# Up projections of 256 tokens: one product takes both halves of a row; the half sums are copied and added ahead of the convolution

## The chip, the cores and the metric

The kernel runs on one core of one Trainium2 chip. The metric is the device time of one execution in microseconds (us). The median of three runs is given; a profiled execution has its own time beside it.

## The reference

Two transformer blocks run over 256 tokens of width 1024 (the first also carries 256 context tokens). Each ends its mixers with a gated feed-forward part whose up projection is convolved over time with three taps:

```python
def depthwise_conv3(u, w, b):
    up = jnp.pad(u, ((0, 0), (1, 1), (0, 0)))
    return up[:, :-2] * w[0] + up[:, 1:-1] * w[1] + up[:, 2:] * w[2] + b

def conv_ffn(h, w_up, conv_w, conv_b, w_down):
    u = depthwise_conv3(h @ w_up, conv_w, conv_b)
    a, g = jnp.split(u, 2, axis=-1)
    return (jax.nn.silu(g) * a) @ w_down
```

There are three such parts. The first (f0) has 512 tokens (context and input); the second (f1, of the first block's second layer) and the third (f2, of the second block) have the 256 input tokens alone. f2 stands behind a plain norm: `f = rms_norm(h, ffn_norm_g) @ w_up`, then the same convolution, silu and product. The inner width is 2816, so 22 tiles of 128 rows for each of the two halves.

## The kernel before

**Numbers in two parts.** Matrix products are made in a 4-byte format that keeps fewer bits than float32. So every operand is held as a high part (rounded) and a low part (what the rounding left), and a product is three products: high weight by high row, high weight by low row, low weight by high row, added in one PSUM bank.

**The stream of weights.** All weights come through one stream of slots of 128x1024 float32 (512 KB). SyncE loads a slot into `raw` (eight buffers). ScalarE rounds it into `whi` (`hi_slot`, L369, a ring of four), GpSimd subtracts and writes `wlo` (`lo_slot`, L374), and TensorE uses both and counts `slot_used`. `whi` of slot n+4 can be made only when slot n is used.

**An up projection (f1, f2).** One slot is one tile of 128 output rows: eight steps k of 128 inputs. `column_tile` (L387 in `slot_products`) makes 8x2 products of 256 columns with the high weight and then 8 with the low weight, all into columns 0 to 255 of PSUM bank j%4. Only these wait for the low weight. The slots alternate between the two halves of the inner width, so a pair q of slots (2q, 2q+1: even and odd below) gives one hidden tile. There are 44 slots; the first two are made by `first_tiles` together with the norm before, the other 42 by `up_tile`, of which 40 in a hardware loop of five turns.

**What follows each pair.** Each engine goes through its own queue in order.
- ScalarE (`up_pair` in `ffn_act`): `u` = middle tap and bias of the even tile (L829), `hi_slot` of the slot four ahead (L369), the same two for the odd tile, then silu (L835) once both tiles have all taps, then the high part of the hidden tile (L838, `hid`) once VectorE has multiplied.
- VectorE (`ffn_dve`): two outer taps of each tile (L880, then L883, which also signals that the bank is free, `f1_free` or `f2_free`), the product of both halves (L891), and the low part of the hidden tile (L897, signals `pair`). In f2 every tile is first multiplied in PSUM by the norm's root (`scaled`, L873), and the product of pair q-1 stands between the two `scaled` of pair q (`scaled_pair`). In f1 pair q is finished before pair q+1 begins.
- TensorE waits for `free` of the tile four back before it writes a bank.

**The down projection (dn1, dn2)** of the same stages already uses `joined_products`: the hidden tile's high and low part lie side by side, one product of 512 columns with the high weight gives both half sums in one bank (L407), one of 256 columns with the low weight is added to the first half (L408); `join_residual` adds the two half sums to the residual. Its first two slots need hidden tiles 0 to 15; the third needs all 22.

## Time and profile before

| | us |
|---|---|
| median of three runs | 1292.85 |
| lowest, highest | 1292.79, 1293.17 |
| the profiled execution | 1292.37 |
| its span in the trace | 1290.1 |
| up projection f1 in the trace (from its start to the first product of dn1) | about 814 to 935 |
| up projection f2 (likewise) | about 1110 to 1229 |

All that is read from the trace is measured within the span; 2.3 us of the profiled execution lie around it. A row of a timeline has the start of an instruction, its length, engine, line and what it writes and reads; lengths of neighbours on an engine overlap by some 0.1 us, so distances between starts are what counts. "Chain" below is a sequence of instructions on several engines in which each is released by the one before.

### The profile page before, as it was taken

What the parts mean: (1) busy time and instruction counts of PE and PEld (TensorE: products, weight loads), DVE (VectorE), ACT (ScalarE), POOL (GpSimd) and SP (SyncE); (2) the same over time, 40 slices, a digit from 0 to 9 for tenths busy, and PEclk for the clock granted to TensorE, in tenths of its full rate; (3) what the DMA queues carried; (4) which work ended last, traced back from release to release, by engine and by line L of the source; (5) the groups of instructions that cost most, each with busy time, mean ns of one, the idle gap of its engine ahead of it and who ended that gap; (6) DMA issues with size and microseconds to landing.
All of it is one profiled execution on the core that took longest, in us unless ns stands there. A gap on an engine that the chain in (4) does not pass through costs nothing.

```text
span 1290.1 us, 21238 instructions
## 1 busy us (share of the span) xinstructions
PE 1254.8 (97%) x7656; PEld 1070.1 (83%) x7656; DVE 597.9 (46%) x1081; ACT 716.8 (56%) x1096; POOL 715.8 (55%) x335
## 2 busy tenths in 40 slices
PE   5999999999999999999998999999999999999999
PEld 1688668788888888888777658899999987999998
DVE  3424672237444444201167464555543585666621
ACT  3572356336544454322277554777775667877752
POOL 0442234353444444454445033688899874988897
PEclk8999999999999999999999999999999999999999
DMA  9523753741332233533623334555566540655664
GB/s 360 203 97 104 277 198 132 286 168 68 108 103 98 98 103 109 228 114 127 223 86 115 117 144 154 197 197 195 196 212 200 180 144 34 217 198 192 198 208 129
DMA packets 60129, 210.11 MB, mean 163 GB/s; under 512 B 6432, under 2 KB 9760, under 8 KB 59936
## 3 DMA queue, kind: packets, MB, share of 16 engines
q1 hardware_dynamic: 59632, 207.52, 46.7%
q10 hardware_dynamic: 432, 1.70, 0.3%
q8 instruction: 43, 0.70, 0.2%
q14 instruction: 22, 0.18, 0.1%
HBM read 208.15 MB, written 1.05 MB: 162 GB/s over the span
## 4 chain that ended last, share of the span: by engine, by line
PE 73%; POOL 12%; issue 6%; DVE 4%; ACT 2%; DMA 2%; SPq 1%; POOLq 0%; DVEq 0%; ACTq 0%
PE ps L387 52%; POOL wlo L374 12%; PE ps L407 3%; PE ps L525 2%; DMA raw<-wstream 2%; PE ps L408 1%; PE ps L1626 1%; PE ps L1605 1%; PE ps L1221 1%; PE ps L453 1%; PE ps L1209 1%; SPq L347 1%; PE ps L435 1%; PE ps L445 1%; ACT whi L369 1%
## 5 line engine op out<-in xcount | busy, mean ns | idle before, releaser
L374 POOL TENSOR_TENSOR wlo<-raw,whi 128x1024 fp32r<-128x1024 f32 x291 | 687.8, 2383 | 499.9 <-ACT whi L369 499.6
L369 ACT ACTIVATE whi<-raw 128x1024 fp32r<-128x1024 f32 x291 | 306.5, 1056 | 188.2 <-PE ps L387 94.2
L387 PE MATMUL ps<-Hhi_,whi 128*128 128x256 f32 (+1 forms) x1336 | 379.8, 314 | 0.1
L387 PE MATMUL ps<-Hlo_,whi 128*128 128x256 f32 (+1 forms) x1336 | 376.3, 311 | 0.0
L387 PEld LDWEIGHTS ps<-Hhi_,whi 128*128 128x128 f32 x1336 | 255.1, 191 | 16.5 <-issue 4.1
L387 PEld LDWEIGHTS ps<-Hlo_,whi 128*128 128x128 f32 x1336 | 255.1, 191 | 13.6 <-issue 1.4
L387 PE MATMUL ps<-Hhi_,wlo 128*128 128x256 f32 (+1 forms) x1336 | 224.9, 311 | 0.3 <-POOL wlo L374 0.3
L387 PEld LDWEIGHTS ps<-Hhi_,wlo 128*128 128x128 f32 x1336 | 193.8, 191 | 12.9 <-POOL wlo L374 0.5
L829 ACT ACTIVATE u<-ps,par 128x256 f32<-128x256 f32 (+1 forms) x132 | 82.6, 626 | 82.7 <-PE ps L387 78.2
L407 PE MATMUL ps<-hid,whi 128*128 128x512 f32 x352 | 115.8, 383 | 0.2 <-DVE hid L897 0.2
L880 DVE SCALAR_TENSOR_TENSOR u<-ps,par,u 128x255 f32<-128x255 f32 (+1 forms) x132 | 73.2, 555 | 80.8 <-ACT u L829 80.1
L408 PE MATMUL ps<-hid,wlo 128*128 128x256 f32 x352 | 95.9, 273 | 0.0
L883 DVE SCALAR_TENSOR_TENSOR u<-ps,par,u 128x255 f32<-128x255 f32 (+1 forms) x132 | 75.5, 572 | 17.8 <-DVE u L880 0.5
L1007 DVE SCALAR_TENSOR_TENSOR XT<-ps,ada,XT 128x256 f32<-128x256 f32 x40 | 17.9, 480 | 137.9 <-PE ps L387 135.3
L407 PEld LDWEIGHTS ps<-hid,whi 128*128 128x128 f32 x352 | 66.5, 189 | 9.6 <-DVE hid L897 0.5
L408 PEld LDWEIGHTS ps<-hid,wlo 128*128 128x128 f32 x352 | 67.6, 192 | 0.0
L387 PE MATMUL ps<-hidhi,whi 128*128 128x512 f32 x176 | 66.9, 380 | 0.0
L387 PE MATMUL ps<-hidlo,whi 128*128 128x512 f32 x176 | 66.7, 379 | 0.0
L525 PE MATMUL ps<-raw,cs 128*32 128x512 f32 x304 | 44.0, 636 | 13.9 <-DMA raw<-wstream 13.8
L835 ACT ACTIVATE ps<-u 128x256 f32<-128x256 f32 (+1 forms) x66 | 30.3, 460 | 48.0 <-DVE u L883 47.6
L891 DVE TENSOR_TENSOR ps<-ps,u 128x256 f32<-128x256 f32 (+1 forms) x66 | 34.4, 521 | 32.6 <-ACT ps L835 32.5
L838 ACT ACTIVATE hid<-ps 128x256 f32 (+1 forms) x44 | 28.1, 639 | 26.2 <-DVE ps L891 26.2
(349 smaller groups left out, 1787.6 us busy)
## 6 DMA issues: line engine op xcount, KB each, us to landing
raw<-wstream SPq DMA_DIRECT2D x367, 512.0 KB, 3.5
Haside_lo<-wstream SPq DMA_DIRECT2D x8, 512.0 KB, 6.4
Haside_hi<-wstream SPq DMA_DIRECT2D x8, 512.0 KB, 9.5
Paside<-wstream SPq DMA_DIRECT2D x4, 512.0 KB, 5.3
XT<-x_t SPq DMA_DIRECT2D x1, 1024.0 KB, 10.4
XT<-ctx_t SPq DMA_DIRECT2D x1, 1024.0 KB, 12.6
memx<-mem_t ACTq DMA_DIRECT2D x1, 1024.0 KB, 5.6
out_t<-XT SPq DMA_DIRECT2D x1, 640.0 KB, 6.4
```

The lines of the kernel that those rows point to most:

```text
L369: nc.scalar.activation(whi[:, n % RING, :], raw[:, r % RAWS, :], ACT.Copy).then_inc(S["hi_ready"], 1)
L374: nc.gpsimd.tensor_tensor(wlo[:, r, :], raw[:, r, :], whi[:, n % RING, :].bitcast(F32), ALU.subtract).then_inc(S["lo_ready"], 1)
L387: mm = nc.tensor.matmul(o, a, b, start=start, stop=stop)
L407: nc.tensor.matmul(ps[:, bank, :], high[:, c], rows(k0 + k), start=start and k == 0, stop=False)
L408: mm = nc.tensor.matmul(ps[:, bank, 0:T], low[:, c], xhi(k0 + k), start=False, stop=stop and k == kn_ - 1)
L525: mm = nc.tensor.matmul(ps[32 * g:32 * g + 32, MOD_BANK[batch], :], cs[:, k, 6 - 2 * v:38 - 2 * v], rows[:, 512 * (k % 2):512 * (k % 2) + ...
L829: nc.scalar.activation(acc[:, j % 4, :], ps[:, j % 4, 0:ntok], ACT.Identity, scale=pdyn(f"cw{f}_1", i * 8 + j), bias=pdyn(f"cb{f}", i * 8 ...
L835: nc.scalar.activation(ps[:, HID_BANK, 0:ntok], acc[:, (2 * q + 1) % 4, :], ACT.Silu).then_inc(S[f"{t}_s"], 1)
L838: nc.scalar.activation(hid_row(hi, q, i), in_turn(ps[:, HID_BANK, 0:ntok]), ACT.Copy).then_inc(S[f"{t}_hi"], 1)
L880: nc.vector.scalar_tensor_tensor(seg(acc, 1, T), seg(tile, 0, T - 1), pdyn(f"cw{f}_0", i * 8 + j), seg(acc, 1, T), ALU.mult, ALU.add).then ...
L883: nc.vector.scalar_tensor_tensor(seg(acc, 0, T - 1), seg(tile, 1, T), pdyn(f"cw{f}_2", i * 8 + j), seg(acc, 0, T - 1), ALU.mult, ALU.add). ...
L891: nc.vector.tensor_tensor(hf, hf, uu[:, 2 * q % 4, :], ALU.mult).then_inc(S[f"{t}_hf"], 1)
```

## The change

- The 256-token rows keep their high and low part side by side: in place of `Nhi` and `Nlo` (one tensor for high, one for low) there are `Na` and `Nb`, each with 512 columns per k: high in columns 0 to 255, low behind it. All readers and writers of these rows follow; the instructions and their shapes stay.
- The 42 later up tiles of f1 and of f2 are made by `joined_products`: 8 products of 512 columns and 8 of 256. Columns 0 to 255 of the bank then hold one half sum, 256 to 511 the other. The two first tiles of a stage stay as they were.
- f1: VectorE copies the second half sum of each such tile to SBUF (`half_sums`, two buffers) and adds it to the first in PSUM. Only then ScalarE makes `u`. The product of pair q-1 moves between the two tiles of pair q, its low part behind them.
- f2: ScalarE makes the copy and, right behind it, the `hi_slot` of the slot four ahead; VectorE adds, then multiplies by the norm's root; then ScalarE makes `u`.
- `joined_products` waits for the high and the low weight ahead of its first product.

```diff
             def up_tile(j, i):
 
                 pe.wait_ge(S[f"{t}_free"], i * 8 + j + 1)
-                column_tile(pe, s0 + j, j % 4, xhi, xlo, ntok, i)
+                if ntok == TT:
+                    column_tile(pe, s0 + j, j % 4, xhi, xlo, ntok, i)
+                else:
+                    joined_products(pe, s0 + j, i, j % 4, 0, KD, lambda k: rows[:, k], xhi, True, True)
...
                 for j in (2 * q, 2 * q + 1):
+                    joined = f and (j >= 4 or q == 1)
                     if f == 2:
-                        act.wait_ge(S["f2_r"], i * 8 + j + 1)
+                        if joined:
+                            act.wait_ge(S["slot_used"], i * 8 + used(s0 + j))
+                            nc.scalar.activation(half_sums(j), ps[:, j % 4, T:TT], ACT.Copy).then_inc(S["f_c"], 1)
+                            hi_slot(act, s0 + RING + j, i)
+                        act.wait_ge(S["f_r"], 4 * FF_T - 4 + 2 * (i * 8 + j + 1))
+                    elif joined:
+                        act.wait_ge(S["f_r"], 2 * (i * 8 + j - 1))
                     else:
                         act.wait_ge(S["slot_used"], i * 8 + used(s0 + j))
                     nc.scalar.activation(acc[:, j % 4, :], ps[:, j % 4, 0:ntok], ACT.Identity,
                                          scale=pdyn(f"cw{f}_1", i * 8 + j), bias=pdyn(f"cb{f}", i * 8 + j)).then_inc(S[f"{t}_u"], 1)
-                    hi_slot(act, s0 + RING + j, i)
+                    if f < 2 or not joined:
+                        hi_slot(act, s0 + RING + j, i)
...
+            def joined(j, i):
+
+                tile = ps[:, j % 4, 0:T]
+                dve.wait_ge(S["slot_used"], i * 8 + used(s0 + j))
+                nc.vector.tensor_copy(half_sums(j), ps[:, j % 4, T:TT]).then_inc(S["f_r"], 1)
+                dve.wait_ge(S["f_r"], 2 * (i * 8 + j - 2) + 1)
+                nc.vector.tensor_tensor(tile, tile, half_sums(j), ALU.add).then_inc(S["f_r"], 1)
+
             def scaled(j, i):
 
-                dve.wait_ge(S["slot_used"], i * 8 + used(s0 + j))
-                tile = ps[:, j % 4, 0:ntok]
-                nc.vector.tensor_tensor(tile, tile, rstd[:, T:TT], ALU.mult).then_inc(S["f2_r"], 1)
+                tile = ps[:, j % 4, 0:T]
+                first = isinstance(i, int) and j < 2
+                if first:
+                    dve.wait_ge(S["slot_used"], used(s0 + j))
+                else:
+                    dve.wait_ge(S["f_c"], i * 8 + j - 1)
+                    nc.vector.tensor_tensor(tile, tile, half_sums(j), ALU.add).then_inc(S["f_r"], 1)
+                    dve.wait_ge(S["f_r"], 4 * FF_T - 4 + 2 * (i * 8 + j) + 1)
+                nc.vector.tensor_tensor(tile, tile, rstd[:, T:TT], ALU.mult).then_inc(S["f_r"], 2 if first else 1)
...
-            def scaled_pair(q, i):
-
-                scaled(2 * q, i)
-                product(q - 1, i)
-                scaled(2 * q + 1, i)
+            def joined_pair(q, i):
+
+                ready = scaled if f == 2 else joined
+                if f == 2:
+                    product(q - 1, i)
+                ready(2 * q, i)
+                if f == 1:
+                    product(q - 1, i)
+                    ready(2 * q + 1, i)
                 product_low(q - 1, i)
+                if f == 2:
+                    ready(2 * q + 1, i)
                 taps(q, i)
```

ScalarE in f2, pair 1 (the last pair ahead of the hardware loop, whose body has the same order), from the silu of pair 0 to the silu of pair 1. Before (L829 is `u`, L369 the high part of a weight slot, L835 silu, L838 the high part of the hidden tile):

```order
L835 ACTIVATE ps<-u 128x256 [waits f2_pair,f2_free]
L838 ACTIVATE hid<-ps 128x128x2 [waits f2_hf]
L829 ACTIVATE u<-ps,par 128x256 [waits f2_r,f2_pair]
L369 ACTIVATE whi<-raw 128x1024 [waits slot_used,raw_in1]
L829 ACTIVATE u<-ps,par 128x256 [waits f2_r]
L369 ACTIVATE whi<-raw 128x1024 [waits slot_used,raw_in2]
L835 ACTIVATE ps<-u 128x256 [waits f2_pair,f2_free]
```

The same stretch now (L838 is the copy into `rstd` or `modrow`, L845 `u`, L852 silu, L855 the high part of the hidden tile):

```order
L852 ACTIVATE ps<-u 128x256 [waits f2_pair,f2_free]
L855 ACTIVATE hid<-ps 128x128x2 [waits f2_hf]
L838 ACTIVATE rstd<-ps 128x256 [waits slot_used,f2_pair]
L369 ACTIVATE whi<-raw 128x1024 [waits slot_used,raw_in1]
L845 ACTIVATE u<-ps,par 128x256 [waits f_r]
L838 ACTIVATE modrow<-ps 128x256 [waits slot_used]
L369 ACTIVATE whi<-raw 128x1024 [waits slot_used,raw_in2]
L845 ACTIVATE u<-ps,par 128x256 [waits f_r]
L852 ACTIVATE ps<-u 128x256 [waits f2_pair,f2_free]
```

Both copies stand behind the hidden tile of the pair before, and the odd tile's copy behind the even tile's `u`.

VectorE in f2, the same pair, before:

```order
L873 TENSOR_TENSOR ps<-ps,rstd 128x256 [waits slot_used]
L891 TENSOR_TENSOR ps<-ps,u 128x256 [waits f2_s,f2_free]
L873 TENSOR_TENSOR ps<-ps,rstd 128x256 [waits slot_used]
L897 TENSOR_TENSOR hid<-ps,hid 128x128x2 [waits f2_hi]
L880 SCALAR_TENSOR_TENSOR u<-ps,par,u 128x255 [waits f2_u]
L883 SCALAR_TENSOR_TENSOR u<-ps,par,u 128x255 [waits f2_c1]
L880 SCALAR_TENSOR_TENSOR u<-ps,par,u 128x255 [waits f2_u]
L883 SCALAR_TENSOR_TENSOR u<-ps,par,u 128x255 [waits f2_c1]
```

and now (L922 product, L902 add, L904 multiplication by the root, L928 low part of the hidden tile, L911 and L914 the taps):

```order
L922 TENSOR_TENSOR ps<-ps,u 128x256 [waits f2_s,f2_free]
L902 TENSOR_TENSOR ps<-ps,rstd 128x256 [waits f_c]
L904 TENSOR_TENSOR ps<-ps,rstd 128x256 [waits f_r]
L928 TENSOR_TENSOR hid<-ps,hid 128x128x2 [waits f2_hi]
L902 TENSOR_TENSOR ps<-ps,modrow 128x256 [waits f_c]
L904 TENSOR_TENSOR ps<-ps,rstd 128x256 [waits f_r]
L911 SCALAR_TENSOR_TENSOR u<-ps,par,u 128x255 [waits f2_u]
L914 SCALAR_TENSOR_TENSOR u<-ps,par,u 128x255 [waits f2_c1]
L911 SCALAR_TENSOR_TENSOR u<-ps,par,u 128x255 [waits f2_u]
L914 SCALAR_TENSOR_TENSOR u<-ps,par,u 128x255 [waits f2_c1]
```

What waited for TensorE (`slot_used`) now waits for ScalarE's copy (`f_c`), and two adds have come in.

VectorE in f1, pair 1, now (L890 copy, L892 add; before, L897 followed L891 directly and the taps followed L897, with no copy and no add):

```order
L890 COPY rstd<-ps 128x256 [waits slot_used]
L892 TENSOR_TENSOR ps<-ps,rstd 128x256 [waits f_r]
L922 TENSOR_TENSOR ps<-ps,u 128x256 [waits f1_s,f1_free]
L890 COPY modrow<-ps 128x256 [waits slot_used]
L892 TENSOR_TENSOR ps<-ps,modrow 128x256 [waits f_r]
L928 TENSOR_TENSOR hid<-ps,hid 128x128x2 [waits f1_hi]
L911 SCALAR_TENSOR_TENSOR u<-ps,par,u 128x255 [waits f1_u]
```

Here the copy waits for TensorE alone, and VectorE does both it and the add.

## Rows read from the trace of the kernel before

**Rows 1.** The costliest group of GpSimd: line, shapes, count, busy us, mean ns, idle before.
```profile
L374 POOL TENSOR_TENSOR wlo<-raw,whi 128x1024 fp32r<-128x1024 f32 x291 | 687.8, 2383 | 499.9 <-ACT whi L369 499.6
```

**Rows 2.** Busy time of each engine in the middle of f1, TensorE's granted clock, DMA.
```profile
838.00:944.00 106.00, 106.00 (x925) 105.27 (x925) 55.73 (x118) 77.13 (x121) 92.39 (x40) 1.00 0.59 197
```

**Rows 3.** The chain that ended last, in order of time: f2's later 42 tiles.
```profile
1116.25 112.57 PE ps L387 x1008
```

**Rows 4.** TensorE in dn1, timeline: two products of 512 columns, eight k apart.
```profile
969.67 0.38 PE L407 MATMUL ps<-hid,whi 128*128 128x512 f32 x1
...
972.29 0.38 PE L407 MATMUL ps<-hid,whi 128*128 128x512 f32 x1
```

**Rows 5.** VectorE in f2, timeline of somewhat more than one pair.
```profile
1161.59 0.48 DVE L883 SCALAR_TENSOR_TENSOR u<-ps,par,u 128x255 f32<-128x255 f32 x1
1161.99 0.42 DVE L873 TENSOR_TENSOR ps<-ps,rstd 128x256 f32<-128x256 f32 x1
1162.61 0.43 DVE L891 TENSOR_TENSOR ps<-ps,u 128x256 f32<-128x256 f32 x1 [0.20 <-ACT ps L835]
1164.53 0.43 DVE L873 TENSOR_TENSOR ps<-ps,rstd 128x256 f32<-128x256 f32 x1 [1.49 <-PE ps L387]
1164.87 0.62 DVE L897 TENSOR_TENSOR hid<-ps,hid 128x256 f32 x1
1165.34 0.45 DVE L880 SCALAR_TENSOR_TENSOR u<-ps,par,u 128x255 f32<-128x255 f32 x1
...
1166.33 0.47 DVE L880 SCALAR_TENSOR_TENSOR u<-ps,par,u 128x255 f32<-128x255 f32 x1
1166.95 0.48 DVE L883 SCALAR_TENSOR_TENSOR u<-ps,par,u 128x255 f32<-128x255 f32 x1
```

**Rows 6.** ScalarE in f2, timeline of the same pair.
```profile
1162.18 0.39 ACT L835 ACTIVATE ps<-u 128x256 f32<-128x256 f32 x1 [0.89 <-DVE u L883]
1163.17 0.64 ACT L838 ACTIVATE hid<-ps 128x256 f32 x1 [0.60 <-DVE ps L891]
1163.60 0.53 ACT L829 ACTIVATE u<-ps,par 128x256 f32<-128x256 f32 x1
1164.02 1.05 ACT L369 ACTIVATE whi<-raw 128x1024 fp32r<-128x1024 f32 x1
1165.14 0.56 ACT L829 ACTIVATE u<-ps,par 128x256 f32<-128x256 f32 x1
```

**Rows 7.** ScalarE in f1, timeline: `u` of an odd tile.
```profile
881.60 0.56 ACT L829 ACTIVATE u<-ps,par 128x256 f32<-128x256 f32 x1 [0.53 <-PE ps L387]
```

**Rows 8.** VectorE in f1, timeline: the tap that this `u` released.
```profile
882.30 0.48 DVE L880 SCALAR_TENSOR_TENSOR u<-ps,par,u 128x255 f32<-128x255 f32 x1 [0.68 <-ACT u L829]
```

**Rows 9.** VectorE in f2, timeline: last tap of pair 0, of pair 1, of pair 21.
```profile
1119.30 0.48 DVE L883 SCALAR_TENSOR_TENSOR u<-ps,par,u 128x255 f32<-128x255 f32 x1
...
1123.86 0.48 DVE L883 SCALAR_TENSOR_TENSOR u<-ps,par,u 128x255 f32<-128x255 f32 x1
...
1231.27 0.48 DVE L883 SCALAR_TENSOR_TENSOR u<-ps,par,u 128x255 f32<-128x255 f32 x1
```

**Rows 10.** TensorE, timeline: first product of the third slot of dn2.
```profile
1234.28 0.48 PE L407 MATMUL ps<-hid,whi 128*128 128x512 f32 x1 [0.23 <-DVE hid L897]
```

**Rows 11.** VectorE behind f1, timeline: last tap; then a copy and an add depending on it.
```profile
936.53 0.48 DVE L883 SCALAR_TENSOR_TENSOR u<-ps,par,u 128x255 f32<-128x255 f32 x1
...
941.49 0.42 DVE L981 COPY rstd<-ps 128x256 f32<-128x256 f32 x1 [1.94 <-ACT ps L962]
942.02 0.42 DVE L984 TENSOR_TENSOR rstd<-ps,rstd 128x256 f32<-128x256 f32 x1
```

**Rows 12.** TensorE, timeline: first product of the third slot of dn1.
```profile
940.09 0.38 PE L407 MATMUL ps<-hid,whi 128*128 128x512 f32 x1
```

**Rows 13.** TensorE in two stretches of 7 us between f0 and f1: busy, clock, DMA.
```profile
656.00:663.00 7.00, 5.51 (x24) 1.00 0.61 225
...
684.00:691.00 7.00, 7.00 (x41) 0.76 0.23 75
```

More of the change, by code:

```diff
@@ L225, in build @@
         Fhi, Flo = (x[:, 0:KD * TT].rearrange("p (k t) -> p k t", t=TT) for x in (Hhi_, Hlo_))
-        Nhi, Nlo = (woven(x[:, 48:48 + KD * TT]) for x in (Hhi_, Hlo_))
+        Na, Nb = (woven(x[:, 48:48 + KD * TT]) for x in (Hhi_, Hlo_))
         with ExitStack() as same:
@@ L763, in norm_dve, with half_sums @@
             low(len(items) - 1)
+        def half_sums(j):
+            return (rstd[:, 0:T], modrow[:, 0:T])[j % 2]
         def hid_row(x, q, i=0):
@@ L771, in ffn_pe @@
             s0, t = START[f"up{f}"], f"f{f}"
-            xhi, xlo = H(0, TT) if ntok == TT else N(T, T)
+            rows = {1: Na, 2: Nb}.get(f)
+            xhi, xlo = H(0, TT) if ntok == TT else N(rows)
             firsts = 3 if ntok == TT else 2
@@ L920, in ffn_dve @@
                 taps(0, 0)
-                scaled_pair(1, 0)
+            if ntok == T:
+                if f == 1:
+                    taps(0, 0)
+                joined_pair(1, 0)
                 with dve.Fori(0, 5) as i:
                     for q in range(2, 6):
-                        scaled_pair(q, i)
+                        joined_pair(q, i)
                 product(5, 4)
@@ L1054, in after_residual @@
                     nc.scalar.activation(XT[:, m, T:TT], y, ACT.Copy)
-                    nc.scalar.activation(Nhi[:, m, P:T], in_turn(y), ACT.Copy, scale=pc("g_sffn", m)).then_inc(S["n_hi"], 1)
+                    nc.scalar.activation(Nb[:, m, 0:P], in_turn(y), ACT.Copy, scale=pc("g_sffn", m)).then_inc(S["n_hi"], 1)
             for m in range(KD):
@@ L1071, in after_square @@
                     dve.wait_ge(S["n_hi"], NORM_FIRST["sffn"] + m + 1)
-                    nc.vector.scalar_tensor_tensor(Nlo[:, m, P:T], in_turn(ps[:, banks[m], 0:T]), pc("g_sffn", m), Nhi[:, m, P:T].bitcast(F32),
+                    nc.vector.scalar_tensor_tensor(Nb[:, m, P:T], in_turn(ps[:, banks[m], 0:T]), pc("g_sffn", m), Nb[:, m, 0:P].bitcast(F32),
                                                    ALU.mult, ALU.subtract).then_inc(S["n_lo"], 1)
@@ L1637, in out_part @@
                     o, n, c = ps[:, tile, 0:T], (mo + tile) % RING, slice(h * P, (h + 1) * P)
-                    nc.tensor.matmul(o, whi[:, n, c], Nhi[:, h, 0:P], start=h == 0, stop=False)
-                    nc.tensor.matmul(o, whi[:, n, c], Nlo[:, h, 0:P], start=False, stop=False)
-                    mm = nc.tensor.matmul(o, wlo[:, RAW_OF[mo + tile] % RAWS, c], Nhi[:, h, 0:P], start=False, stop=h == MH - 1)
+                    nc.tensor.matmul(o, whi[:, n, c], Nb[:, h, 0:P], start=h == 0, stop=False)
+                    nc.tensor.matmul(o, whi[:, n, c], Nb[:, h, P:T], start=False, stop=False)
+                    mm = nc.tensor.matmul(o, wlo[:, RAW_OF[mo + tile] % RAWS, c], Nb[:, h, 0:P], start=False, stop=h == MH - 1)
                     if h == MH - 1:
@@ L1669, in mla_pe @@
                 pe.wait_ge(S["mo_x"], m + 1)
-                column_tile(pe, mo + m, m % 4, *N(0, T), T)
+                column_tile(pe, mo + m, m % 4, *N(Nb), T)
         def mla_act(act):
@@ L1872, in sec_pe @@
         def sec_pe(pe):
-            xhi, xlo = N(T, T)
+            xhi, xlo = N(Nb)
             mhi, mlo = memhi, memlo
@@ L1962, in sec_pe @@
                         o = ps[:, (1, 4)[tt], :]
-                        a, b = (x[:, k, P:T, tt] for x in (Nhi, Nlo))
+                        a, b = Nb[:, k, 0:P, tt], Nb[:, k, P:T, tt]
                         his.append((o, k2 * 512, 512, False, a, k == 0, False))
@@ L1993, in out_part @@
                             last = final and n == n1 - 1
-                            nc.tensor.matmul(o, whi[:, r, c], Nhi[:, k, 0:P], start=n == 0, stop=False)
-                            nc.tensor.matmul(o, whi[:, r, c], Nlo[:, k, 0:P], start=False, stop=False)
-                            mm = nc.tensor.matmul(o, wlo[:, q, c], Nhi[:, k, 0:P], start=False, stop=last)
+                            nc.tensor.matmul(o, whi[:, r, c], Na[:, k, 0:P], start=n == 0, stop=False)
+                            nc.tensor.matmul(o, whi[:, r, c], Na[:, k, P:T], start=False, stop=False)
+                            mm = nc.tensor.matmul(o, wlo[:, q, c], Na[:, k, 0:P], start=False, stop=last)
                             if last:
@@ L2126, in out_high @@
                 act.wait_ge(S["b_o"], n + 1)
-                nc.scalar.activation(Nhi[:, mixed(n), 0:P], in_turn(ps[:, 7, 0:T]), ACT.Copy).then_inc(S["b_ohi"], 1)
+                nc.scalar.activation(Na[:, mixed(n), 0:P], in_turn(ps[:, 7, 0:T]), ACT.Copy).then_inc(S["b_ohi"], 1)
             nc.scalar.preload_act_table(ACT.Sigmoid)
@@ L2186, in conv_silu @@
                 act.wait_ge(S["s_cs"], 2)
-                nc.scalar.activation(Nhi[:, 4:6, 0:P], ps[:, 6, :].rearrange("p (k i a) -> p k i a", k=2, a=2), ACT.Copy).then_inc(S["s_chi"], 1)
+                nc.scalar.activation(Na[:, 4:6, 0:P], ps[:, 6, :].rearrange("p (k i a) -> p k i a", k=2, a=2), ACT.Copy).then_inc(S["s_chi"], 1)
             turned(0)
@@ L2368, in norms @@
                 "mix0": (full, [(S["amod"], 2)], TT, am_(0, 0), ada_col(0, 0), first_rows(Fhi), first_rows(Flo)),
-                "ffn0": (full, [(S["amod"], 4)], TT, am_(0, 1), ada_col(0, 3), *dsts[TT]),
-                "mix1": (full, [(S["amod"], 5)], TT, am_(1, 0), ada_col(1, 0), *dsts[TT]),
-                "ffn1": (half, [(S["amod"], 6)], T, am1(1, 1), ad1(1, 3), *dsts[T]),
-                "smix": (half, [], T, g("g_smix"), None, *dsts[T]),
+                "ffn0": (full, [(S["amod"], 4)], TT, am_(0, 1), ada_col(0, 3), *dsts),
+                "mix1": (full, [(S["amod"], 5)], TT, am_(1, 0), ada_col(1, 0), *dsts),
+                "ffn1": (half, [(S["amod"], 6)], T, am1(1, 1), ad1(1, 3), *N(Na)),
+                "smix": (half, [], T, g("g_smix"), None, *N(Nb)),
             }
```

20 lines of the change are left out of this document (10 added, 10 removed).

## The prediction

> **What bounds the kernel now.** I read the windows of each engine first, then the chain that ended last, then the timelines of single pairs, since the change is worth only what the up stages f1 and f2 let through. In the middle of f1 TensorE is busy all 106.00 us at full clock [rows 2]; in f2 the chain runs on TensorE without a break over all 42 later tiles [rows 3]. So in both stages TensorE ends last. 1008 products in 112.57 us are 0.1117 us each; a tile of 24 takes 2.680 us, a pair of tiles 5.36. GpSimd is close behind: 2.38 us a slot [rows 1], so 0.30 us of air. What the reader has to see next is the second limit, one that no busy share shows: a chain through ScalarE and VectorE that closes on itself once a pair, because the hidden tile of pair q-1 stands in ScalarE's queue ahead of all work for pair q. Its steps are in rows 5 to 8.
>
> **That chain before, in f2.** From the last tap of a pair (L883, odd tile): to silu 0.59 (1161.59 to 1162.18), to the product 0.43 (to 1162.61), to the hidden tile's high part 0.56 (to 1163.17), to `u` of the next even tile 0.43 (to 1163.60) [rows 5, 6]: 2.01 us. Then `u` to `whi` 0.42, `whi` to the odd `u` about 1.05 (its length) [rows 6], odd `u` to its first tap 0.70 (881.60 to 882.30) [rows 7, 8], first to second tap 0.62 (1166.33 to 1166.95) [rows 5]. Sum 4.80 us, under 5.36, so TensorE hides it. Once it is seen running nearly free: between the last taps of pairs 0 and 1, 4.56 us [rows 9]; that pair stands ahead of the hardware loop, where the waits use no registers.
>
> **TensorE's part of the change.** A joined tile is 8 products of 512 and 8 of 256 columns. dn1 has just this form: eight k take 2.62 us (969.67 to 972.29) [rows 4]. Saved per tile: 2.680 - 2.620 = 0.060 us; 42 tiles in each stage, so 2.5 us in f1 and 2.5 in f2, 5.0 in all, if TensorE remains the bound. The columns streamed are the same 768 per k; only eight starts and weight loads per tile fall away, and so the gain is small. At 2.62 a slot GpSimd's 2.38 still fits. By the Trainium skill ("TensorE: Matmul & The Clock Gate", Back-to-back issue gap: N columns at 2.4 GHz plus about 2.5 ns) a tile goes from 2.620 to 2.600 us, and the saving would be an estimated 1.7 us in all; the trace of dn1 against f2 shows 0.060 a tile, and I go by the trace.
>
> The new wait for the low weight ahead of a tile, where only its last third needed it, costs nothing while GpSimd runs ahead. In f1 `whi` of the slot four ahead comes later than before (below), by my sum about 3.2 us behind the end of the even tile; with 1.06 of `whi` and 2.38 of `wlo` the weight is ready at 6.7, and TensorE wants it three tiles on, at 7.86.
>
> **f1: the chain after.** VectorE now does copy and add. Steps from the last tap: to the even copy 0.40 (as 1161.59 to 1161.99) [rows 5]; copy to its add 0.57 (0.53 for such a pair outside the loop [rows 11]; in the loop a dependent step costs 0.15 over its length [rows 5], so 0.42 + 0.15); add to product 0.34 (1164.53 to 1164.87) [rows 5]. That is 1.31, later than silu (1.02), so it counts. Then hidden tile 0.56, even `u` 0.43, `whi` 0.42, odd `u` 1.05, first tap 0.70, second tap 0.62. Sum 5.09 us. TensorE needs 2 x 2.62 = 5.24. So it remains the bound, by 0.15 us a pair, and f1 keeps its 2.5 us. VectorE's own work in a pair, by starts, is 2 x (0.57 + 0.34) + 0.34 + 0.48 + 0.60 + 0.40 + 0.62 + 0.40 = 4.66 us; not the bound either. Banks: an even tile's last tap comes some 5 us after its end, TensorE wants the bank at 7.86.
>
> At f1's end something is given back. The third slot of dn1 needs the last hidden tile. Before, it started at 940.09, two slots of 2.62 after the last up tile (934.85), unbroken; the last tap came 1.68 after that end [rows 11, 12]. In f2, where VectorE does one step per tile first, the last tap comes at 1166.95, 2.50 after the tile's end (0.08 ahead of 1164.53) [rows 5]; f1 now has one dependent step more, 3.07. From last tap to the third slot of dn2 it is 1234.28 - 1231.27 = 3.01 [rows 9, 10]. So the third slot can start at 6.08, where TensorE is ready at 5.24: a wait of about 0.85 us. f1 nets -2.5 + 0.85 = -1.7 us.
>
> **f2: the chain after.** Here the copy stands on ScalarE, behind the hidden tile, and VectorE's add and multiplication stand between it and `u`; then the odd copy stands behind the even `u`, so that both tiles go through this one after the other. The steps:
> - last tap to silu, product, hidden tile, next on ScalarE (now the even copy): 2.01, as before.
> - copy to add 0.43 (no row shows this copy; silu, 0.39 long and also waited for by VectorE, gives it: 1162.18 to 1162.61 [rows 5, 6]; the copy of 0.42 on VectorE [rows 11] says the same size), add to multiplication 0.57, multiplication to `u` 0.61 (1164.53 to 1165.14) [rows 5, 6]: 1.61, total 3.62. `whi`, put in this gap, is hidden: 0.42 + 1.05 is less.
> - `u` to the odd copy 0.42: 4.04. Copy, add, multiplication 1.00: 5.04.
> - multiplication to the even taps 0.40, from there to the odd tile's first tap 0.99 (1165.34 to 1166.33) [rows 5]: 6.43 (through `u` it would be 0.61 + 0.70 = 1.31, less). Second tap 0.62: 7.05 us.
>
> So a pair takes 7.05 us, where TensorE needs 5.24. TensorE writes at most four banks ahead, so it falls into this step and idles 1.8 us a pair. What is late next is dn2: its third slot waits for the last hidden tile, as it does already [rows 10]. The time there follows the last tap of pair 21. Before it came at 1231.27; after: 1119.30 + (4.56 + 7.05 - 4.80 = 6.81) for pair 1 + 20 x 7.05 = 1267.1. Delay +35.8 us, and dn2 behind it runs at TensorE's pace as before, so it all reaches the end. The 2.5 us that TensorE saves in f2 vanish in its waits.
>
> **Sum.** 1292.37 - 1.7 + 35.8 = 1326.5 us for the profiled execution; the median of the runs stands 0.5 above it, so **1327 us**, 2.6% slower. Everything else in the change (`Na`, `Nb`) has the same instructions and costs nothing; nothing but addresses moves.
>
> Bounds of the unknown prices. The list gave 4.80 where the free pair showed 4.56 [rows 9]; scaled alike, a pair costs 6.70, and f2 gives 6.70 x 20 - 107.4 + 1.9 = +28.5; with f1's full -2.5: 1318. Upwards, 0.1 us more for each of the five or six new hops (register waits) is 7.6 a pair and +47 us in f2: 1338.
>
> **Rivals.**
> 1. f1's chain becomes the bound too. Its air is 0.15 us against some twelve hops; 0.05 us more on each gives 5.65 a pair, 0.29 over the 5.36 of before, 21 pairs: +6 in place of -1.7, so 1334 us. For it: the thinness of the margin. Against: the free pair was faster than the list.
> 2. TensorE's clock falls in f2. It would idle 1.8 of 7.05 us, busy 74%. At 1.2 GHz a pair takes 10.5 us; if ten pairs ran so, +34 more: 1361. For it: the clock has been granted at 0.76 behind a stretch of waits; against: 5.51 busy of 7 us kept 1.00 [rows 13], about the same share. The Trainium skill (same page, A second HAM failure mode) tells of kernels whose clock oscillates when TensorE idles briefly between groups as it cycles through PSUM banks; the first row just named speaks against it here.
> 3. The other side: f2 stays bound by TensorE, and the change is faster. The mechanism: if ScalarE and VectorE took the new steps in time that now is idle, the loop would stay under 5.24 us and both stages would save their 2.5 us less the 0.85: 1292.85 - 4.2 = 1288.7. It decides at 5.24 us a pair; my sum is 1.8 above, and the order of ScalarE's queue (both copies behind the hidden tile) leaves no way to overlap them. The two tiles' extra hops alone (2 x 1.0 us of copy and add to multiplication) would have to shrink to nothing.
> 4. A tie would need the f2 loop at 5.4 to 5.5; nothing in the rows sits there.
>
> **How the numbers follow.** Main case 0.72; rival 1 0.19; rival 2 0.04; rival 3 0.03; tie 0.02. A measurement of this kernel can tell about 0.2%, 2.6 us, from no change. Slower by more: 0.95; within: 0.02; faster: 0.03. The range takes the main case with its bounds and rival 1: 1315 to 1341.
>
> **What would show it.** In the profile after: f2's last taps 7.0 us apart instead of 5.36, VectorE's add (L902) waiting for ScalarE's copy (L838), TensorE waiting in f2 for VectorE's tap L914, about 1.8 us a pair; TensorE's share of the span down. In f1 pairs at 5.24 us with VectorE's copy (L890) waiting for TensorE, joined products 0.327 us per k, and a wait of about 0.85 us at the third slot of dn1. Wrong if f2's pairs stand at 5.24 to 5.4 us, or if `whi` or `wlo` is what TensorE waits for.

## Result: 1326.2 us, and the profile after

| | before | changed |
|---|---|---|
| median of the runs beside each other | 1292.89 us (4 runs, 1292.79 to 1293.17) | 1326.20 us (4 runs, 1325.30 to 1327.59) |
| ratio, 95% interval | | 1.0254 (1.0242 to 1.0266) |
| profiled execution, span | 1292.37, 1290.1 us | 1325.30, 1323.0 us |

The change makes the kernel slower by 2.5%. The forecast was 1327 us in a range of 1315 to 1341. The total is near, yet some terms of its sum were off in opposite directions and partly cancel.

First the page's costliest groups. GpSimd's group has the same size as in [rows 1], only its idle time has grown from 499.9 to 533.5 us. New is the group of f2's joined products, with 23.6 us of idle time ahead of it, put down to VectorE's tap L914.

```profile
L374 POOL TENSOR_TENSOR wlo<-raw,whi 128x1024 fp32r<-128x1024 f32 x291 | 687.0, 2378 | 533.5 <-ACT whi L369 533.3
...
L407 PE MATMUL ps<-Hlo_,whi 128*128 128x512 f32 x336 | 112.4, 386 | 23.6 <-DVE u L914 23.5
```

TensorE's waits from 1110 to 1290 us of the changed kernel (who waited for whom: us in total, times, longest) say how often. Before, this stretch held one wait, of 0.2 us, for the hidden tile.

```profile
PE ps L407 <- DVE u L914: 23.5, 17, 1.4
PE ps L407 <- DVE hid L928: 5.2, 1, 5.2
PE ps L407 <- POOL wlo L374: 0.8, 1, 0.8
```

The tap is waited for once a pair, 1.4 us each (23.5 / 17); by the pairs' own time TensorE has 1.6 us a pair to spare (6.86 - 5.24), where the forecast had 1.8. Then there is one large wait where dn2 needs the last hidden tile, and 0.8 us once for `wlo`, the wait that the change moved to the head of a tile. So the weights aren't the bound here.

**One pair of f2.** VectorE's timeline of the changed kernel, from one pair's last tap to the next one's (start us, length, line, tile, idle before and releaser):

```profile
1179.98 0.48 DVE L914 SCALAR_TENSOR_TENSOR u<-ps,par,u 128x255 f32<-128x255 f32 x1
...
1181.00 0.43 DVE L922 TENSOR_TENSOR ps<-ps,u 128x256 f32<-128x256 f32 x1 [0.53 <-ACT ps L852]
...
1182.44 0.43 DVE L902 TENSOR_TENSOR ps<-ps,rstd 128x256 f32<-128x256 f32 x1 [1.00 <-ACT rstd L838]
1182.91 0.43 DVE L904 TENSOR_TENSOR ps<-ps,rstd 128x256 f32<-128x256 f32 x1
...
1184.40 0.43 DVE L902 TENSOR_TENSOR ps<-ps,modrow 128x256 f32<-128x256 f32 x1 [0.54 <-ACT modrow L838]
1184.86 0.43 DVE L904 TENSOR_TENSOR ps<-ps,rstd 128x256 f32<-128x256 f32 x1
...
1186.84 0.48 DVE L914 SCALAR_TENSOR_TENSOR u<-ps,par,u 128x255 f32<-128x255 f32 x1
```

ScalarE's timeline of the same pair. `rstd` and `modrow` under L838 are the copies of the even and the odd tile's second half.

```profile
1180.58 0.39 ACT L852 ACTIVATE ps<-u 128x256 f32<-128x256 f32 x1 [1.40 <-DVE u L914]
1181.56 0.63 ACT L855 ACTIVATE hid<-ps 128x256 f32 x1 [0.60 <-DVE ps L922]
1181.98 0.42 ACT L838 ACTIVATE rstd<-ps 128x256 f32<-128x256 f32 x1
1182.30 1.04 ACT L369 ACTIVATE whi<-raw 128x1024 fp32r<-128x1024 f32 x1
1183.53 0.56 ACT L845 ACTIVATE u<-ps,par 128x256 f32<-128x256 f32 x1 [0.18 <-DVE ps L904]
1183.99 0.37 ACT L838 ACTIVATE modrow<-ps 128x256 f32<-128x256 f32 x1
```

Read together, the two engines hand over to each other without a break: silu +0.60, product +0.42, hidden tile +0.56, even copy +0.42, add +0.46, multiplication +0.47, `u` +0.62, odd copy +0.46, add +0.41, multiplication +0.46, the taps up to the last +1.98. The sum is 6.86 us, one pair. TensorE isn't in that circle; neither is GpSimd.

**Stage by stage**, from VectorE's last taps and TensorE's slots:

| stretch | before | after | difference |
|---|---|---|---|
| start to last tap of f1's pair 0 | 824.56 | 825.20 | +0.64 |
| from there to the third slot of dn1 | 115.53 | 113.85 | -1.68 |
| from there to the last tap of f2's pair 0 | 179.21 | 179.86 | +0.65 |
| from there to the last tap of pair 21 | 111.97 | 143.36 | +31.39 |
| from there to the third slot of dn2 | 3.01 | 2.96 | -0.05 |
| from there to dn2's end | 52.70 | 54.57 | +1.87 |

They add up to 32.8 us of the 32.9 between the spans. The first, +0.64, arises ahead of the first changed instruction; over the executions profiled for this text that tap stands anywhere from 823.8 to 827.1 us (827.05 in experiment 3, 826.17 in experiment 2), so it is variation between executions.

f1 keeps TensorE as its bound. VectorE's timeline there: last taps 5.24 us apart, and the odd tile's copy waits for TensorE.

```profile
873.18 0.48 DVE L914 SCALAR_TENSOR_TENSOR u<-ps,par,u 128x255 f32<-128x255 f32 x1
...
875.54 0.42 DVE L890 COPY modrow<-ps 128x256 f32<-128x256 f32 x1 [0.63 <-PE ps L408]
...
878.42 0.48 DVE L914 SCALAR_TENSOR_TENSOR u<-ps,par,u 128x255 f32<-128x255 f32 x1
```

**Behind f1**, in dn1, 0.65 us of the 1.68 are lost again. TensorE's timeline shows the third slot and, 28 k later, a product over VectorE's sums of the context's squares, which stands in TensorE's queue behind the second output tile:

```profile
939.05 0.48 PE L407 MATMUL ps<-hid,whi 128*128 128x512 f32 x1 [0.67 <-DVE hid L928]
...
948.72 0.70 PE L822 MATMUL ps<-rstd,con 128*128 128x256 f32 x2 [0.24 <-DVE rstd L1024]
```

Before, the same product started without a wait, 9.17 us behind the third slot (949.26 - 940.09, [rows 12]); now it is 9.67:

```profile
949.26 0.60 PE L813 MATMUL ps<-rstd,con 128*128 128x256 f32 x2
```

The third slot has moved forward by 1.04 us, VectorE's last sums, on which the product waits, by only 0.40 (from 948.12 to 947.72). That is 0.50 of the 0.65. Another 0.10 is the first product of the third slot, which takes 0.48 behind its wait and 0.38 without one.

**Behind f2** there is a loss that the forecast doesn't have. TensorE's timeline at the third slot of dn2, the counterpart of [rows 10]:

```profile
1265.23 0.79 PE L407 MATMUL ps<-hid,whi 128*128 128x512 f32 x1 [5.23 <-DVE hid L928]
...
1266.02 0.63 PE L407 MATMUL ps<-hid,whi 128*128 128x512 f32 x1
...
1269.16 0.38 PE L407 MATMUL ps<-hid,whi 128*128 128x512 f32 x1
...
1269.49 0.38 PE L407 MATMUL ps<-hid,whi 128*128 128x512 f32 x1
```

And the windows around it (stretch, its length, TensorE, weight load, VectorE, ScalarE, GpSimd busy, granted clock, DMA share, GB/s), with one of f2's middle first:

```profile
1130.00:1250.00 120.00, 96.38 (x565) 84.68 (x564) 77.87 (x176) 78.18 (x139) 83.02 (x36) 1.00 0.48 157
...
1260.00:1265.00 5.00, 0.00 (x0) 0.00 (x0) 3.30 (x8) 2.77 (x5) 3.53 (x2) 0.73 0.37 126
1265.00:1270.00 5.00, 4.77 (x17) 4.18 (x18) 0.77 (x3) 1.90 (x3) 4.54 (x2) 0.59 0.00 0
1270.00:1275.00 5.00, 5.00 (x32) 4.58 (x32) 0.25 (x1) 1.89 (x3) 4.32 (x3) 1.00 0.68 209
```

In 5.23 us without work TensorE's granted clock falls to the lower of its two levels (1.2 GHz). The first six k take 0.65 us each ((1269.16 - 1265.23) / 6) in place of 0.33, which is 1.9 us too much, and that is the +1.87 of the table. In f2's middle the clock stayed at 1.00 although TensorE was busy for only 96.38 of 120 us.

### The profile page after: what moved, and what is told of

Its sections match the earlier page's. It is cut to its first block, busy times and chain, and to the rows that moved or that the text cites. A ratio compares the mean times of both kernels' runs of the same rounds, so it can differ in the third digit from the quotient of the medians.

```text
span 1323.0 us, 20253 instructions
## 1 busy us (share of the span) xinstructions
PE 1258.4 (95%) x6984; PEld 1048.9 (79%) x6984; DVE 647.0 (49%) x1207; ACT 730.0 (55%) x1138; POOL 715.0 (54%) x335
## 4 chain that ended last, share of the span: by engine, by line
PE 62%; POOL 19%; issue 10%; DVE 4%; ACT 3%; DMA 2%; POOLq 0%; SPq 0%; ACTq 0%; DVEq 0%
PE ps L387 41%; POOL wlo L374 18%; PE ps L407 3%; PE ps L526 2%; DMA raw<-wstream 2%; PE ps L408 1%; PE ps L1666 1%; PE ps L1645 1%; PE ps L1261 1%; PE ps L1249 1%; PE ps L454 1%; ACT whi L369 1%; PE ps L436 1%; PE ps L446 1%; PE ps L1229 1%
## 5 line engine op out<-in xcount | busy, mean ns | idle before, releaser
L374 POOL TENSOR_TENSOR wlo<-raw,whi 128x1024 fp32r<-128x1024 f32 x291 | 687.0, 2378 | 533.5 <-ACT whi L369 533.3
L369 ACT ACTIVATE whi<-raw 128x1024 fp32r<-128x1024 f32 x291 | 306.7, 1057 | 190.4 <-PE ps L387 94.7
L387 PE MATMUL ps<-Hlo_,whi 128*128 128x512 f32 (+1 forms) x784 | 217.4, 340 | 0.1
L387 PE MATMUL ps<-Hhi_,whi 128*128 128x512 f32 (+1 forms) x544 | 186.6, 365 | 0.0
L387 PEld LDWEIGHTS ps<-Hlo_,whi 128*128 128x128 f32 x784 | 125.5, 190 | 15.7 <-issue 3.2
L407 PE MATMUL ps<-Hlo_,whi 128*128 128x512 f32 x336 | 112.4, 386 | 23.6 <-DVE u L914 23.5
L845 ACT ACTIVATE u<-ps,par 128x256 f32<-128x256 f32 (+1 forms) x132 | 83.2, 630 | 78.0 <-PE ps L387 67.6
L387 PE MATMUL ps<-Hhi_,wlo 128*128 128x512 f32 (+1 forms) x504 | 114.9, 371 | 0.0
L407 PE MATMUL ps<-Hhi_,whi 128*128 128x512 f32 x336 | 110.2, 382 | 0.0
L387 PEld LDWEIGHTS ps<-Hhi_,whi 128*128 128x128 f32 x544 | 97.0, 189 | 14.5 <-issue 2.4
L911 DVE SCALAR_TENSOR_TENSOR u<-ps,par,u 128x255 f32<-128x255 f32 (+1 forms) x132 | 73.4, 556 | 65.8 <-ACT u L845 65.7
L387 PEld LDWEIGHTS ps<-Hhi_,wlo 128*128 128x128 f32 x504 | 92.6, 189 | 12.4
L407 PEld LDWEIGHTS ps<-Hlo_,whi 128*128 128x128 f32 x336 | 63.5, 189 | 36.8 <-issue 28.4
L408 PE MATMUL ps<-Hlo_,wlo 128*128 128x256 f32 x336 | 91.6, 273 | 0.0
L408 PE MATMUL ps<-Hhi_,wlo 128*128 128x256 f32 x336 | 91.6, 273 | 0.0
L914 DVE SCALAR_TENSOR_TENSOR u<-ps,par,u 128x255 f32<-128x255 f32 (+1 forms) x132 | 75.5, 572 | 17.8 <-DVE u L911 0.5
L407 PEld LDWEIGHTS ps<-Hhi_,whi 128*128 128x128 f32 x336 | 63.5, 189 | 8.8
```

The source lines that it names most:

```text
L369: nc.scalar.activation(whi[:, n % RING, :], raw[:, r % RAWS, :], ACT.Copy).then_inc(S["hi_ready"], 1)
L374: nc.gpsimd.tensor_tensor(wlo[:, r, :], raw[:, r, :], whi[:, n % RING, :].bitcast(F32), ALU.subtract).then_inc(S["lo_ready"], 1)
L387: mm = nc.tensor.matmul(o, a, b, start=start, stop=stop)
L407: nc.tensor.matmul(ps[:, bank, :], high[:, c], rows(k0 + k), start=start and k == 0, stop=False)
L408: mm = nc.tensor.matmul(ps[:, bank, 0:T], low[:, c], xhi(k0 + k), start=False, stop=stop and k == kn_ - 1)
L845: nc.scalar.activation(acc[:, j % 4, :], ps[:, j % 4, 0:ntok], ACT.Identity, scale=pdyn(f"cw{f}_1", i * 8 + j), bias=pdyn(f"cb{f}", i * 8 ...
```

## The experiments

Edits are against the changed kernel unless told otherwise; each ratio is against the kernel before on the same chip.

**1. The change in f1 alone.** f2 is as before, in TensorE's products and in the other engines' steps.

```diff
-                if ntok == TT:
+                if ntok == TT or f == 2:
                     column_tile(pe, s0 + j, j % 4, xhi, xlo, ntok, i)
```

> The change in f1 alone; f2 as before. My theory: f1 stays bound by TensorE, its 42 tiles give 0.060 us each (2.5 us) and the third slot of dn1 takes 0.7 us of that back: 1292.9 - 1.8 = 1291.1 us, pairs in f1 5.24 us apart. Rival (f1 carries part of the loss through its own chain or through later stages): 1293 to 1297.

Measured: 1292.15 us (11 runs), ratio 0.9990 (0.9981 to 0.9999), a gain of 1.3 us (0.1 to 2.5). f1's own stretch gains its 1.7 us again; the +0.65 behind it is there too (179.82 us from dn1's third slot to f2's first last tap), though f2 is untouched. So it comes with the change of f1. The forecast for this run was 1291.1; that loss behind f1 was not in it.

**2. The change in f2 alone.** The same condition with `f == 1`, and f1's steps as before.

> The change in f2 alone; f1 as before. My theory: the whole loss is here, 6.85 us a pair: 1326.2 + 1.1 to 1.8 = 1327.5 us. Rival (the two stages share the loss): clearly under 1326.

Measured: 1327.03 us (4 runs), ratio 1.0263 (1.0247 to 1.0278). The two halves of the change add up (34.0 us lost here, 1.3 gained in experiment 1, 33.3 lost by the whole change, each against its own runs of before), and all of the loss comes with f2's part.

**3. TensorE's part alone.** Products joined in f1 and f2; the second half sum is left out, so copy and add go, and `u`, taps and weights are in the order of before.

```diff
-                            act.wait_ge(S["slot_used"], i * 8 + used(s0 + j))
-                            nc.scalar.activation(half_sums(j), ps[:, j % 4, T:TT], ACT.Copy).then_inc(S["f_c"], 1)
...
-                    nc.vector.tensor_tensor(tile, tile, half_sums(j), ALU.add).then_inc(S["f_r"], 1)
```

> Joined products in f1 and f2, but the second half sum is left out: no copy, no add, ScalarE and VectorE as before the change. It shows what the joined products are worth if nothing else had to be paid. My theory: 84 tiles x 0.060 us = 5.0 us, so 1287.9 us, pairs in both stages 5.24 us apart. The estimate from the Trainium skill's spacing per product: 1.7 us, 1291.2. Rival (another limit, GpSimd or the weights, is right behind TensorE): gain under 3 us.

Measured: 1288.81 us (6 runs), ratio 0.9963 (0.9951 to 0.9975), that is 4.8 us (3.2 to 6.3). The price from [rows 3, 4], 0.060 us a tile, gives 5.0. In the trace twenty pairs of f2 take 105.00 us (1123.69 to 1228.69), before 107.41: 0.060 us a tile. The run speaks against a gain of 1.7 us.

Where the 0.060 comes from can be read off products of 512 columns alone, which f0 has in the kernel before. Fourteen starts take 3.02 us, 0.2157 each:

```profile
599.82 0.38 PE L387 MATMUL ps<-hidlo,whi 128*128 128x512 f32 x1
...
602.84 0.38 PE L387 MATMUL ps<-hidlo,whi 128*128 128x512 f32 x1
```

A product of 256 columns takes 0.1117 [rows 3], so two of them cost 0.008 us more than one of 512, and a tile replaces eight such couples. By the Trainium skill ("TensorE: Matmul & The Clock Gate", Back-to-back issue gap: N columns at 2.4 GHz plus about 2.5 ns) the gain would be an estimated 1.7 us. But the same section calls this the gap of an isolated product, and says that it counts too little for short products that each have a weight load. The trace agrees: 256 columns take 0.1117 us against an estimated 0.1092 by the formula, and at 512 columns the two are alike, 0.2157 against 0.2158. So the estimate of 1.7 us used the formula where its section doesn't, and going by the rows was right.

**4. The chain alone.** TensorE in f2 as before (24 products a tile), copy and add kept. The copy reads the tile's only half, so f2's tiles are doubled.

```diff
-                if ntok == TT:
+                if ntok == TT or f == 2:
...
-                            nc.scalar.activation(half_sums(j), ps[:, j % 4, T:TT], ACT.Copy).then_inc(S["f_c"], 1)
+                            nc.scalar.activation(half_sums(j), ps[:, j % 4, 0:T], ACT.Copy).then_inc(S["f_c"], 1)
```

> TensorE in f2 as before the change (24 products of 256 columns a tile), but ScalarE's copy and VectorE's add of the change are kept, in the same places (the copy reads the first half of the bank, so f2's tiles come out doubled ahead of the root: this part of the computation is changed). My theory (the chain alone makes the loss, TensorE's form is without effect in f2): pairs again 6.86 us apart, 1326 us. Rival (the joined products, their 512-column writes or the wait for the low weight have a part in it): clearly under 1320.

Measured: 1325.16 us (4 runs), ratio 1.0244 (1.0227 to 1.0262); pairs 6.85 us apart (1179.47 to 1186.32). The pair's time is the same with the old products, so neither the joined products nor their new wait for `wlo` make the loss.

**5. `whi` behind `u` again.** In f2 the copy stays, `hi_slot` goes back behind `u`, as it stood before the change.

```diff
                             nc.scalar.activation(half_sums(j), ps[:, j % 4, T:TT], ACT.Copy).then_inc(S["f_c"], 1)
-                            hi_slot(act, s0 + RING + j, i)
```

> The changed kernel with ScalarE's high part of the weight slot behind u again in f2, as it stood before, instead of between copy and u. My theory: between copy and u it was hidden (ScalarE waited for VectorE anyway); behind the even u it delays the odd copy by its 0.95, so a pair takes 7.77 us, 21 x 0.91 = +19: 1345 us. Rival (what holds TensorE is weights coming late, by whi being later or earlier): no rise of this size, or a fall.

Measured: 1345.18 us (4 runs), ratio 1.0401 (1.0384 to 1.0419); pairs 7.80 us apart (1180.69 to 1188.49). In ScalarE's queue the odd copy now stands behind `u` and a whole `whi` (1184.69 to 1185.64), which puts 0.95 us more into the chain. This run also teaches how to read a releaser, the instruction that a view names as having ended a wait. TensorE's waits of its f2:

```profile
PE ps L407 <- POOL wlo L374: 31.6, 19, 2.0
PE ps L407 <- DVE hid L926: 5.2, 1, 5.2
```

They name GpSimd. But its timeline there shows it idle 2.53 us ahead of one slot and 0.55 ahead of the next, each time for ScalarE's `whi`:

```profile
1185.81 2.35 POOL L374 TENSOR_TENSOR wlo<-raw,whi 128x1024 fp32r<-128x1024 f32 x1 [2.53 <-ACT whi L369]
1188.71 2.38 POOL L374 TENSOR_TENSOR wlo<-raw,whi 128x1024 fp32r<-128x1024 f32 x1 [0.55 <-ACT whi L369]
```

And ScalarE's `whi` stands behind the `u` of the chain, so the pace is still that of ScalarE and VectorE: their steps from 1180.69 to 1188.49 again follow each other without a break.

TensorE's waits now reach 2.0 us, and its clock falls several times inside f2. One such stretch (its length, TensorE busy, granted clock, DMA share, GB/s):

```profile
1144.00:1148.00 4.00, 4.00 (x19) 0.72 0.22 71
```

The pairs don't show it: from the third on they stand 7.79 to 7.81 us apart all through f2. TensorE isn't in the circle here, and so its lower clock costs nothing.

**6. Both copies first.** Both tiles' copies stand ahead of the first `whi` in ScalarE's queue.

```diff
+                            if j == 2 * q:
+                                for c in (j, j + 1):
+                                    act.wait_ge(S["slot_used"], i * 8 + used(s0 + c))
+                                    nc.scalar.activation(half_sums(c), ps[:, c % 4, T:TT], ACT.Copy).then_inc(S["f_c"], 1)
```

> The changed kernel with both copies of a pair in f2 made one behind the other, ahead of the first high part of a weight slot; still behind the hidden tile of the pair before. My theory: the odd tile's copy, add and multiplication then run beside the even tile's, the chain falls from 6.86 to about 6.25 us, 21 x 0.61 = -13: 1313 us. Rival (the chain's sum is right by accident): no such step.

Measured: 1314.32 us (4 runs), ratio 1.0166 (1.0149 to 1.0183); pairs 6.29 us apart (1175.30 to 1181.59). As expected (6.25 us a pair, 1313 us) the odd copy leaves the chain.

**7. Copies ahead of the hidden tile.** In f2 ScalarE's order is: even copy, silu of the pair before, odd copy, hidden tile, then `u` and `whi` twice. VectorE takes add and multiplication of the even tile ahead of the product, those of the odd tile ahead of the low part. The instructions are the same.

```diff
+            def early_pair(q, i):
+                copied(2 * q, i)
+                gated(q - 1, i)
+                copied(2 * q + 1, i)
+                hidden_high(q - 1, i)
+                middle(q, i)
```

> All of the change, but in f2 ScalarE copies the even half sum ahead of the silu of the pair before and the odd one right behind that silu, and VectorE adds and multiplies the even tile ahead of the product. The same instructions, in another order. My theory (the loss is the order of the queues, not the work added): the chain from last tap to last tap falls from 6.85 to about 5.0 us, TensorE binds again at 5.24 us a pair, and the third slot of dn2 waits about 1.2 us: 1289 to 1290.5 us, faster than both. Rival (the added work of ScalarE and VectorE, PSUM traffic or TensorE's clock makes the loss): stays above 1315.

Measured: 1290.55 us (11 runs), ratio 0.9982 (0.9973 to 0.9991). This beats both kernels: it is below the one before by 0.09 to 0.27%, and 36 us below the changed one with not one instruction less. The expectation, 1289 to 1290.5, was met at its upper edge. Its ScalarE timeline shows what bounds it:

```profile
1161.18 0.38 ACT L859 ACTIVATE rstd<-ps 128x256 f32<-128x256 f32 x1
1161.71 0.39 ACT L874 ACTIVATE ps<-u 128x256 f32<-128x256 f32 x1
1162.95 0.38 ACT L859 ACTIVATE modrow<-ps 128x256 f32<-128x256 f32 x1 [0.85 <-PE ps L408]
1163.23 0.63 ACT L879 ACTIVATE hid<-ps 128x256 f32 x1
1163.65 0.53 ACT L866 ACTIVATE u<-ps,par 128x256 f32<-128x256 f32 x1
```

The odd copy waits for TensorE, pairs are 5.24 us apart (1161.12 to 1166.36), and from f2 on TensorE waits only at dn2's third slot, 1.0 us.

**8. The odd copy behind the hidden tile.** As 7, but the odd copy stands behind `hidden_high`.

```diff
-                copied(2 * q + 1, i)
                 hidden_high(q - 1, i)
+                copied(2 * q + 1, i)
```

> early_copies with the odd tile's copy behind the hidden tile instead of ahead of it. A small step in the chain: 0.3 us more between hidden tile and even u, so that the sum rises from about 5.0 to 5.3 us, just over TensorE's 5.24. Theory: 1290.5 to 1292 us, pairs 5.24 to 5.30 us apart. Rival (an order between hidden tile and copies as in the changed kernel loses everything again): above 1300.

Measured: 1296.20 us (11 runs), ratio 1.0022 (1.0014 to 1.0031): a miss, above the 1290.5 to 1292 that I expected. Pairs stand 5.52 us apart. VectorE's timeline of it:

```profile
1175.31 0.43 DVE L943 TENSOR_TENSOR ps<-ps,modrow 128x256 f32<-128x256 f32 x1 [1.01 <-ACT modrow L859]
1175.77 0.43 DVE L945 TENSOR_TENSOR ps<-ps,rstd 128x256 f32<-128x256 f32 x1
1176.11 0.63 DVE L969 TENSOR_TENSOR hid<-ps,hid 128x256 f32 x1
...
1178.20 0.48 DVE L955 SCALAR_TENSOR_TENSOR u<-ps,par,u 128x255 f32<-128x255 f32 x1
```

I had followed only the branch over ScalarE, from the hidden tile through `u`. The longer one goes over the odd copy (1174.85) and VectorE's queue: add, multiplication, low part, and then four taps in a row up to 1178.20. 0.28 us a pair over 5.24 is 5.6 us in twenty pairs, which is the miss.

**9. All three on VectorE.** f2 has f1's order: VectorE copies, adds and multiplies; ScalarE makes no copy and is back at `u`, `whi`, silu and the hidden tile, in the order of before.

```diff
-                            nc.scalar.activation(half_sums(j), ps[:, j % 4, T:TT], ACT.Copy).then_inc(S["f_c"], 1)
...
+                    nc.vector.tensor_copy(half_sums(j), ps[:, j % 4, T:TT]).then_inc(S["f_r"], 1)
```

> The changed kernel with f2 built like f1: VectorE makes copy, add and multiplication itself, no copy on ScalarE. Theory: the round trip between the engines goes, and with it most of the loss; but VectorE now has by the starts seen 0.46 + 0.46 + 0.34 twice, 0.34, 0.48 and 2.0 of taps, 5.35 us a pair, and the chain through it sums to about 5.45, so it and not TensorE binds: 20 x 0.2 = 4 us over early_copies, about 1295 us, no faster than before the change. Rival (order alone matters, work does not): 1290.5, as early_copies.

Measured: 1293.73 us (12 runs), ratio 0.9999 (0.9991 to 1.0008), no difference from before; expected were about 1295. In the stretch read (1166 to 1179 us) VectorE starts one instruction behind the other and pairs take 5.34 to 5.62 us, 5.40 on average over f2. Taking the copy out of the queue that holds the hidden tile gives back some 33 us, and VectorE's own work is then the bound in that stretch. So work counts too, if far less than order: experiment 7's pairs take 5.25 on average, 3 us less over f2.

**10 and 11. TensorE kept at work ahead of dn2's third slot.** Products of 256 columns in float32 on constants, into a bank that nothing reads, stand ahead of its wait: 44, and then 11.

```diff
+                    if f == 2 and m == 0 and part_ == 2:
+                        keep_running(pe, 7, 11)
```

> The changed kernel with 44 idle products of 256 columns (about 4.9 us) on TensorE ahead of the wait at dn2's third slot. Theory: in the changed kernel the clock falls during the 5.2 us of waiting there and the first 3.7 us behind it run at half speed; kept busy, the clock stays at 1.00 and 1.9 us are won: 1324.3 us. Rival (the products behind that wait are slow for another reason, such as late weights): no gain, the same slow products.

Measured with 44: 1337.76 us (4 runs), ratio 1.0348 (1.0331 to 1.0365). A miss: each such product stands in the trace as two of 0.22 us, so the 44 took 19.16 us, far more than the wait. The slots behind them ran at 0.33 us per k from the first. The next run has 11.

> As dn2_busy with 11 idle products in place of 44: on that run each of these float32 products took 0.435 us (two passes of 0.22), so that 44 of them filled 19.2 us, and 11 should fill 4.8 of the 5.2 us of waiting at dn2's third slot. Theory: the clock stays at 1.00 and the first products behind the wait stand 0.327 us per k apart instead of 0.64, 1.9 us won on the changed kernel: 1324.3 us. Rival (slow for another reason): same slow products, 1326.2.

Measured with 11: 1323.33 us (5 runs), ratio 1.0239 (1.0225 to 1.0252). TensorE's timeline there:

```profile
1259.18 4.91 PE L472 MATMUL ps<-con 128*128 128x256 f32 x22
...
1264.59 0.48 PE L407 MATMUL ps<-hid,whi 128*128 128x512 f32 x1 [0.49 <-DVE hid L930]
```

The wait is filled but for 0.49 us, and the first product of the slot takes 0.48 us in place of 0.79. The two ratios' intervals (1.0242 to 1.0266 without the filling) overlap in part, so the size, some 2 us, rests on the timelines; the times agree with it.

How much is lost behind this wait differs between executions. In four profiled ones TensorE stood still for 5.2 us here, and then ran 5 (experiment 2), 6 (the changed kernel), 7 (experiment 5) or 10 k (experiment 4) slowly, which cost 1.6 to 3.1 us. In experiment 6 it stood still for 3.81 us and the k behind it stood 0.33 us apart at once, but for 0.43 at the first:

```profile
1253.63 0.48 PE L407 MATMUL ps<-hid,whi 128*128 128x512 f32 x1 [3.81 <-DVE hid L930]
```

## Why the forecast held, and where it did not

- **The bound.** Right: the chain between ScalarE and VectorE that closes once a pair and that no busy share shows. Experiment 4 shows it without the joined products, 5, 6 and 7 move the time by moving only the place of instructions: in ScalarE's queue (5 and 6) or in both queues (7).
- **"So a pair takes 7.05 us."** Mis-sized: 6.86. The failed term is the dependent step of add to multiplication, put at 0.57 and measured at 0.47 and 0.46. I had taken [rows 11] and the tap-to-tap step of [rows 5]; both (0.53 and 0.62) are longer than what add and multiplication needed here. The 0.62 is the step of two taps inside the hardware loop; in pair 1, ahead of the loop, the changed kernel takes 0.51 for it (1124.79 to 1125.30), but 0.47 from add to multiplication (1123.07 to 1123.54), as in the loop. So what the loop adds to a tap it doesn't add to these two, and the 0.15 that I had read off the taps was not theirs. With two such steps a pair this is 4.0 us over twenty pairs (0.20 x 20), and in pair 1 another 0.4 (6.39 in place of 6.81). So f2 gave +31.4, not +35.8. The other hops, among them the copy that no row showed (0.46 and 0.41 to its add, taken at 0.43), held within 0.04. The lower bound has a slip of 0.2 us without weight: scaled alike, pair 1 adds 6.70 - 4.56 = 2.1, not 1.9.
- **"dn2 behind it runs at TensorE's pace as before."** Wrong. I had seen that the last hidden tile would be late for dn2, but not worked out how long TensorE would then stand still (5.23 us), nor asked what that does to its clock. It cost 1.87 us. I had weighed the clock in f2 only. In experiments 10 and 11 TensorE was kept at work in that wait, and the clock did not fall.
- **f1.** -1.7 forecast, -1.68 measured. The wait at dn1's third slot was 0.67, not 0.85. The +0.65 us in dn1 was not in the sum: the forecast took it that an earlier third slot makes all of dn1 earlier, but TensorE then waits for other engines' work that follows the last hidden tile. In all four profiled kernels with the changed f1 whose dn1 was read (the changed one, experiments 1, 7 and 8) the two k around that product start 1.07 to 1.09 us apart, in the three others (before, experiments 2 and 3) 0.57 or 0.58. No run took the wait away.
- **TensorE's gain.** 0.060 us a tile: confirmed by experiment 3, and lost whole in f2's waits as forecast. In f1, 1.0 of its 2.5 us were left behind dn1 (-1.68 + 0.65).
- **Rivals.** The first fell: f1's chain fits (pairs at 5.24 us). The second fell in f2, where gaps of up to 1.4 us left the clock at 1.00, but its mechanism appeared one stage later, and inside f2 in experiment 5, with waits of up to 2.0 us. There it left the pairs' time alone: the price put on it, 34 us, took TensorE to be what ends last in f2 at the lower level, and in experiment 5 it wasn't. The third fell as the changed kernel stands, and experiment 7 shows that it wasn't far: I wrote that the queue order leaves no way to overlap the copies, and with another order the loop does stay at 5.24 us.
- **The total.** The median is 0.8 us below the forecast, the profiled execution 1.2 (1325.3 against 1326.5), because -4.4 in f2 and +2.5 in dn1 and dn2 partly cancel, and because variation ahead of f1 added 0.6. The mechanism was tested; the closeness of the total is partly luck.
